# Halo values of a linear-attention layer in four column groups of TensorE, with weights that aren't split

## The edit

The values of the halo tokens are computed in plain float32, from the loaded weights and the float32 window `hw`. Each head has a column group of TensorE of its own: 2 stationary columns, 256 moving ones, and its result in rows 32*head and 32*head+1 of bank 6. The tile `h_st` and the cast that filled it are gone. A raw buffer that held a V unit is now given back when TensorE is done with the unit, and two more raw buffers (at 20480 and 24576) may be used by V units once the last X unit is done. Masks, the halo's keys and their scale follow the new rows. Two semaphores of late loads (`xw_loaded`, `gain_loaded`) become one, `ends_loaded`, awaited once for both.

```diff
@@ -191,6 +191,7 @@
 RAW_SLOTS += [("spare", U["V", KD - 1], NU)] * 2 + [("h", U["xp", XP_LAST], NU)] * 7
 RAW_SLOTS += [(at, U["YT", 0], NU) for at in (0, 4096, 8192, 12288)]
 RAW_SLOTS += [(at, U["YT", 0], NU) for at in (45312, 49408, 53504, 57600, 61696, 65792, 69888, 73984)]
+RAW_SLOTS += [(at, X_END, U["V", KD - 1] + 1) for at in (20480, 24576)]
 RAW = len(RAW_SLOTS)
@@ -240,7 +241,7 @@
             if last[n] is None:
                 return -RAW if RAW_SLOTS[n][1] is None else RAW_SLOTS[n][1]
             u = LOADS[last[n]]
-            return SPLIT_NTH[u] - 5 if u in SPLITS[:5] else taken_at(u)
+            return SPLIT_NTH[u] - 5 if u in SPLITS[:5] else u if WORK[u][0] == "V" else taken_at(u)
         s = min((n for n in range(RAW) if u < RAW_SLOTS[n][2]), key=frees)
         count[s] += 16 * load_parts(WORK[u])
         units[u] = s, count[s], None if last[s] is None else LOADS[last[s]]
@@ -377,7 +377,7 @@
     cum = arena("cum", [P, HEADS, W], F32, 76064)
     wz = arena("wz", [P, HEADS, W], F32, 78144)
     v = arena("v", [P, D], F32, 0)
-    v_h = arena("v_h", [P, D], F32, 4096)
+    v_h = arena("v_h", [P, DV], F32, 4096)
     s_in = arena("s_in", [P, HEADS, DV], F32, 16384)
     hw = arena("hw", [P, KD, W], F32, 83872)
     at_a = arena("at_a", [P, HEADS, P], F32, 8192)
@@ -599,6 +598,9 @@
                 if before in SPLIT_NTH:
                     wait_split(sp, before)
+                    if WORK[before][0] == "V":
+
+                        sp.wait_ge(unit_done, before + 1)
                 elif before is not None:
                     sp.wait_ge(unit_done, before + 1)
@@ -711,7 +713,7 @@
                                                     base=-base, pattern=[[-1, PRE]], channel_multiplier=1))
             order.after(nc.gpsimd.memset(halo_ok[:, :], 1.0))
-            for base in (1, 3):
+            for base in (1, 33, 65, 97):
                 order.after(nc.gpsimd.affine_select(out=halo_ok[:, :], in_=halo_ok[:, :], compare_op=ALU.not_equal, fill=0.0,
                                                     base=-base, pattern=[[256, W]], channel_multiplier=1))
             nc.gpsimd.memset(f32(later_st[:, :]), 0.0).then_inc(setup, 1)
@@ -1131,12 +1133,12 @@
                        ident[:, :].unsqueeze(1).broadcast_to([P, PRE - 1, P]), ALU.mult)
                     tt(diag[:, PRE, :], x_rs[:, S - OWN:], ident[:, :], ALU.mult)
                     tt(diag[:, 0, 0:P - L0], x_rs[:, 0:P - L0], ident[:, L0:], ALU.mult)
-                    after(tt(diag[:, PRE + 1, 0:HK].rearrange("p (a b) -> p a b", b=HALO),
-                             x_rs[:, S - W:S - OWN].unsqueeze(1).broadcast_to([P, 2, HALO]),
-                             ident[:, 0:HK].rearrange("p (a b) -> p a b", b=HALO), ALU.mult))
+                    after(tt(diag[:, PRE + 1, 0:HEADS * HALO].rearrange("p (a b) -> p a b", b=HALO),
+                             x_rs[:, S - W:S - OWN].unsqueeze(1).broadcast_to([P, HEADS, HALO]),
+                             ident[:, :].rearrange("p (a b) -> p a b", b=32)[:, :, 0:HALO], ALU.mult))
                     nc.vector.tensor_reduce(rs_col[:, 1:PRE + 1], diag[:, 1:PRE + 1, :], AX.X, ALU.add)
                     nc.vector.tensor_reduce(rs_col[:, 0:1], diag[:, 0, 0:P - L0], AX.X, ALU.add)
-                    nc.vector.tensor_reduce(rs_col[:, PRE + 1:PRE + 2], diag[:, PRE + 1, 0:HK], AX.X, ALU.add).then_inc(rs_col_ready, 1)
+                    nc.vector.tensor_reduce(rs_col[:, PRE + 1:PRE + 2], diag[:, PRE + 1, 0:HEADS * HALO], AX.X, ALU.add).then_inc(rs_col_ready, 1)
                 elif name == "zmin":
                     dve.wait_ge(z_abs, n + 1)
                     if n == 4:
@@ -1241,9 +1243,6 @@
             for j in range(PRE):
                 need(U["X", j])
-            dve.wait_ge(xg_split, KD + 1)
-            nc.vector.tensor_copy(h_st[:, :, :].rearrange("p k (a b) -> p a k b", a=2),
-                                  f32(h[:, :, :, W0:W0 + HALO])).then_inc(h_copied, 1)
             for d in range(KD):
                 dve.wait_ge(kx_rounded, d + 1)
                 stt(kx_lo[:, d, :], ps[:, d, :], col(A_NORM + d), f32(kx_hi[:, d, :]), ALU.mult,
@@ -1267,9 +1266,9 @@
                 cols = slice(half * HALF, (half + 1) * HALF)
                 ts(v[:, cols], ps[:, 4 + half, :], rs_col[:, PRE:PRE + 1], None, ALU.mult).then_inc(v_ready, 1)
             dve.wait_ge(v_zeroed, 1)
-            for half in range(2):
-                cols = slice(half * HALF, (half + 1) * HALF)
-                ts(v_h[0:HK, cols], ps[0:HK, 6 + half, :], rs_col[0:HK, PRE + 1:PRE + 2], None, ALU.mult).then_inc(v_ready, 1)
+            for hd in range(HEADS):
+                rows = slice(32 * hd, 32 * hd + HALO)
+                ts(v_h[rows, :], ps[rows, 6, 0:DV], rs_col[rows, PRE + 1:PRE + 2], None, ALU.mult).then_inc(v_ready, 1)
             out_to = {"G": sg, "LG": lg, "GA": m_a, "GB": tb}
@@ -1302,7 +1301,8 @@
                     for hd in range(HEADS):
                         dve.wait_ge(at_done, hd + 1)
                         nc.vector.copy_predicated(at_a[:, hd, :], own, ps[:, 2 + hd, 0:P]).then_inc(at_masked, 1)
-                        nc.vector.copy_predicated(at_h[:, hd, :], halo, ps[:, 2 + hd, 256:256 + W]).then_inc(at_masked, 1)
+                        rows = slice(32 * hd, 32 * hd + HALO)
+                        nc.vector.copy_predicated(at_h[rows, hd, :], halo[rows, :], ps[rows, 2 + hd, 256:256 + W]).then_inc(at_masked, 1)
                 elif name == "omean":
                     dve.wait_ge(ssq_done, 1)
                     mean_square(o_ms[:, :, :].rearrange("p (a h) t -> p a (h t)", a=2), ps[:, 2:4, 0:2 * W], DV, "o")
@@ -1657,14 +1656,12 @@
                         pe.wait_ge(kx_split, 4 + half + 1)
                     product(ps[:, 4 + half, :], *hx(k, W0 + HALO, P), *weights(U[step], half * HALF, HALF),
                             k == 0, k == KD - 1)
-                pe.wait_ge(h_copied, 1)
-                for half in range(2):
-                    if k == 0:
-                        pe.wait_ge(kx_split, 6 + half + 1)
-                    w_hi, w_lo = weights(U[step], half * HALF, HALF)
-                    halo = h_st[:, k, :]
-                    mm(ps[0:HK, 6 + half, :], halo, w_hi, start=k == 0, stop=False)
-                    last = mm(ps[0:HK, 6 + half, :], halo, w_lo, start=False, stop=k == KD - 1)
+                if k == 0:
+                    pe.wait_ge(kx_split, 7)
+                for hd in range(HEADS):
+                    rows = slice(32 * hd, 32 * hd + HALO)
+                    last = mm(ps[rows, 6, 0:DV], hw[:, k, 0:HALO], raw(U[step])[:, hd * DV:(hd + 1) * DV], start=k == 0,
+                              stop=k == KD - 1, tile_position=(0, 32 * hd))
                 last.then_inc(unit_done, 1)
             def gate(unit, b, k):
@@ -1748,13 +1745,13 @@
                 elif name == "ot":
                     pe.wait_ge(at_masked, 2 * HEADS)
-                    pe.wait_ge(v_ready, 4)
+                    pe.wait_ge(v_ready, 2 + HEADS)
                     for hd in range(HEADS):
                         for d in range(2):
                             dst = ps[:, 2 + hd, d * W:(d + 1) * W]
                             vals = slice(hd * DV + d * P, hd * DV + (d + 1) * P)
                             mm(dst, s_in[:, hd, d * P:(d + 1) * P], qk[:, hd, :], start=True, stop=False)
-                            mm(dst, v_h[:, vals], at_h[:, hd, :], start=False, stop=False)
+                            mm(dst, v_h[:, d * P:(d + 1) * P], at_h[:, hd, :], start=False, stop=False)
                             last = mm(dst[:, HALO:], v[:, vals], at_a[:, hd, :], start=False, stop=True)
                         last.then_inc(o_done, 1)
                 elif name == "ssq":
```

More of the change, by code:

```diff
@@ L331, in build @@
     pick_r = place("pick_r", [P, PRE], F32R)
-    h_st = place("h_st", [P, KD, HK], F32R)
     x_rs = place("x_rs", [P, S])
@@ L471, in build @@
     qk_ready = sem("qk_ready")
-    h_copied = sem("h_copied")
     cum_ready, wexp, hw_ready = sem("cum_ready"), sem("wexp"), sem("hw_ready")
@@ L490, in build @@
     m_ready = sem("m_ready")
-    xw_loaded, gain_loaded = sem("xw_loaded"), sem("gain_loaded")
+    ends_loaded = sem("ends_loaded")
     x2_squared, x2_summed, h2_ready = sem("x2_squared"), sem("x2_summed"), sem("h2_ready")
@@ L771, in _ @@
                     pool.wait_ge(unit_done, U["xp", XP_LAST] + 1)
-                    pool.dma_start(xw[:, :, :], xT[:, :, W0:TW].rearrange("k p t -> p k t")).then_inc(xw_loaded, 16)
-                    pool.dma_start(gain_row[:, :], final_norm.partition_broadcast(P)).then_inc(gain_loaded, 16)
+                    pool.dma_start(xw[:, :, :], xT[:, :, W0:TW].rearrange("k p t -> p k t")).then_inc(ends_loaded, 16)
+                    pool.dma_start(gain_row[:, :], final_norm.partition_broadcast(P)).then_inc(ends_loaded, 16)
                 else:
@@ L1362, in _ @@
```

(3 more changed lines are left out.)

## The computation

```python
h = rms_norm(x, attn_norm)
p = h @ w_in              # q, k, v, g, f_low, x_lru, lru_gate, gate_a, gate_b
gk = log_sigmoid(f_low @ gla_wf2 + gla_bf2) / 16
o = gla_chunked(q, k, v, gk)        # 4 heads, dk 128, dv 256: o_t = q_t S_t,
                                    # S_t = diag(exp(gk_t)) S_{t-1} + k_t^T v_t
y_a = (rms_norm(o, gla_onorm) * silu(g)) @ gla_wo
y_b = (rg_lru(causal_dwconv(x_lru)) * gelu(lru_gate)) @ lru_wo
x = x + (sigmoid(gate_a) * y_a + sigmoid(gate_b) * y_b) @ w_out
u = causal_dwconv(rms_norm(x, ffn_norm) @ ffn_wup)          # width 3
x = x + (gelu(u_gate) * u_val) @ ffn_wdown
return rms_norm(x, final_norm)      # 1024 tokens, D_MODEL 1024, float32
```

## Where the time went without the edit

| what | value |
|---|---|
| time, median of 3 runs | 581.27 us (580.64 to 581.57) |
| the profiled execution | 579.75 us, its span 578.0 us |
| spans of the eight cores | 570.3 to 578.0 us |
| busy share: TensorE / VectorE / ScalarE / GpSimd | 96% / 65% / 49% / 8% |
| granted TensorE clock, 139 to 170 us | 1.00 of full speed |
| 139 to 170 us: TensorE / VectorE / ScalarE busy | 30.44 / 24.02 / 13.92 us |
| 330 us to the end: TensorE busy | 240.25 of 248.00 us |

### One profiled run, no edit

The page is one execution under the profiler, slowest core; times in us unless marked ns, Lnnn a source line. Parts: engine busy times, 40 slices in busy tenths (PEclk is TensorE's granted clock), DMA queues, the critical chain, the costliest instruction groups (busy, mean ns, idle before and its releaser), DMA issues.

```text
span 578.0 us, 8871 instructions; the slowest of 8 cores (570.3 to 578.0 us)
## 1 busy us (share of the span) xinstructions
PE 552.4 (96%) x3423; PEld 480.0 (83%) x3423; DVE 375.4 (65%) x616; ACT 280.4 (49%) x389; POOL 43.8 (8%) x93
## 2 busy tenths in 40 slices
PE   2989999999999999999899999999999999999995
PEld 2858689788778889788687788888999999999994
DVE  2787863326955548085949979992772477767775
ACT  4666753126432233176546591945623454444445
POOL 5043000001000000202100002120000000000000
PEclk9999999999999999999899999999999999999999
DMA  7652418203331316646623127879999999999920
GB/s 215 211 196 88 148 36 265 100 1 109 109 145 58 115 37 178 191 170 156 171 70 110 48 60 215 312 114 232 368 336 333 323 333 334 327 329 335 338 93 36
DMA packets 40383, 106.15 MB, mean 184 GB/s; under 512 B 9379, under 2 KB 15011, under 8 KB 40342
## 3 DMA queue, kind: packets, MB, share of 16 engines
q1 hardware_dynamic: 36950, 97.97, 52.1%
q0 software_dynamic: 3392, 7.62, 6.4%
HBM read 98.50 MB, written 0.52 MB: 171 GB/s over the span
## 4 chain that ended last, share of the span: by engine, by line
PE 77%; DMA 10%; DVE 6%; ACT 2%; issue 2%; SPq 2%; POOL 0%; DVEq 0%; ACTq 0%
PE ps L1471 29%; PE ps L1437 13%; PE ps L1438 13%; PE ps L1439 13%; DMA stack<-xc_lo 4%; DMA x_T<-xT 4%; PE ps L1687 3%; DMA w_raw<-wts 2%; PE ps L1682 2%; DVE w_lo L1061 1%; DVE x_sq L1101 1%; SPq L657 1%; DVE conv L1193 1%; SPq L645 1%; ACT lw L972 0%
## 5 line engine op out<-in xcount | busy, mean ns | idle before, releaser
L1471 PEld LDWEIGHTS ps<-h,w_raw 128*128 128x128 f32 x768 | 89.0, 190 | 1.7
L1471 PE MATMUL ps<-h,w_raw 128*128 128x130 f32 x768 | 89.3, 274 | 0.0
L799 ACT ACTIVATE w_hi<-w_raw 128x1024 fp32r<-128x1024 f32 (+2 forms) x55 | 54.6, 998 | 64.5 <-PE ps L1439 42.2
L1471 PEld LDWEIGHTS ps<-hw,w_raw 128*128 128x128 f32 x688 | 79.5, 190 | 2.3 <-DVE m_a L1292 0.7
L1471 PE MATMUL ps<-hw,w_raw 128*128 128x130 f32 x688 | 80.7, 275 | 0.5 <-DVE m_a L1292 0.5
L1061 DVE TENSOR_TENSOR w_lo<-w_raw,w_hi 128x1024 fp32r<-128x1024 f32 (+1 forms) x47 | 58.4, 1248 | 34.1 <-ACT w_hi L799 34.0
L1437 PE MATMUL ps<-h,w_hi 128*128 128x512 f32 x176 | 70.3, 399 | 1.0 <-DVE h L1095 1.0
L1438 PE MATMUL ps<-h,w_hi 128*128 128x512 f32 x176 | 69.4, 394 | 0.0
L1439 PE MATMUL ps<-h,w_lo 128*128 128x512 f32 x176 | 69.3, 394 | 0.0
L1193 DVE SCALAR_TENSOR_TENSOR conv<-x_at,prm,conv 128x1023 f32<-128x1023 f32 (+2 forms) x33 | 42.3, 1282 | 4.8 <-ACT conv L894 4.0
L1437 PEld LDWEIGHTS ps<-h,w_hi 128*128 128x128 f32 x176 | 33.1, 188 | 9.3 <-issue 1.7
(11 more groups left out here) (281 smaller groups left out, 1054.0 us busy)
## 6 DMA issues: line engine op xcount, KB each, us to landing
w_raw<-wts SPq DMA_DIRECT2D x157, 512.0 KB, 18.4
x_T<-xT SPq DMA_DIRECT2D x7, 513.0 KB, 15.5
w_raw<-xrow SPq DMA_DIRECT2D x7, 512.0 KB, 5.3
stack<-xc_hi POOLq DMA_DIRECT2D x16, 160.0 KB, 6.1
w_raw<-wts SPq DMA_DIRECT2D x11, 128.0 KB, 11.3
w_raw<-wts SPq DMA_DIRECT2D x32, 40.0 KB
stack<-xc_lo POOLq DMA_DIRECT2D x8, 160.0 KB, 7.8
rest_r<-mixed POOLq DMA_DIRECT2D x8, 160.0 KB, 3.1
```

Of the source, the lines that this page charges most:

```text
L799: fn(hi[:, cols], raw(v)[:, cols], ACT.Copy).then_inc(w_rounded, 1)
L1471: return mm(ps[:, bank, 0:W], raw(u)[:, at:at + P], x_part, start=start, stop=stop)
```

## Timing with the edit

New time over old: 1.0053, so slower.

The kernel after the change takes 584.85 us (median of 6 runs) against 581.19 us before, run beside it; the ratio is 1.0053, 95% interval 1.0034 to 1.0072. It is slower by half a per cent, about 3 us. One of the six runs (594.55 us) was disturbed and is left out of the ratio.

What follows compares the result with a forecast made beforehand. VectorE's chain was taken to bound most of the value stage, so of 1.6 to 3.2 us less TensorE work only units 0, 6 and 7 count, 0.6 to 1.2 us; forecast 580.4 us, 0.9 us less, range 578.9 to 585.0 us.

Steps and rivals of the forecast that it cites:

- the four column groups run side by side: Value stage, halo part of each unit: about 0.44 us plus 0.1 to 0.3 us for the tiled layout, against 0.93 us.
- The feared other case: Value stage: groups run one after another, 1.77 us against 0.93 us a unit, 6.7 us over eight; kernel about 586 us.
- VectorE's chain takes up what units 1 to 5 save: Value stage, 141.81 to 161.18: the chain runs through VectorE, so shortening units 1 to 5 only lengthens TensorE's wait.
- the gain counts once the path is clear: Units 0, 6 and 7 count, 0.6 to 1.2 us; TensorE is nearly full behind the stage, so the gain should last.
- the sentence on the load of xp6: Behind the value stage: the load that landed at 165.10 should, with two more raw buffers, be issued no later.

## Review

### Why the prediction was wrong

The forecast was 580.4 us, 0.9 us faster; measured were 584.85 against 581.19 us, 0.53% slower (0.34% to 0.72%). The time lies just inside the stated range, up to 585.0 us, and that is luck: the upper end stood for column groups that run one after another, and they don't.

**The main cause** is a raw weight buffer that is given back later. The halo matmuls now read the unsplit weights, so each of the eight weight units of the value stage (V0 to V7) holds its buffer until TensorE is done with it, where before it was free once VectorE had split it. The unit that TensorE takes behind V7, xp6, loads into the buffer of V6. Its load now starts at V6's end, 3.7 us behind V6's start, and needs 3.3 us, and the high and low parts that are made from it 2.4 us more; V7 covers only 3.55 us of that. TensorE stands idle for 2.3 us and starts xp6 9.34 us behind V6 instead of 7.57 us. The held buffers put alone into the kernel before made it slower by the same share (583.24 us, ratio 1.0050), and issuing xp6's load ahead of xp8's, so that it takes V5's buffer, turned the whole change into a gain (579.96 us, ratio 0.9973, interval 0.9951 to 0.9995).

**A second cost hangs on the first.** Behind the idle wait the granted clock halves for 3.4 us on four of eight cores, and xp6 takes 12.8 us there instead of 11.2 us. With nine matmuls added behind V7, so that TensorE was busy through the same wait, no core showed it, and xp6 took 11.1 to 11.2 us on all. The page "TensorE: Matmul & The Clock Gate" of the Trainium skill, Part 1, says that a hardware block sets the clock by how busy the engine has been; these traces agree, with half clock on four cores behind the idle wait and on none behind the filled one. Since the kernel's time is that of the slowest core, half of the cores are enough. On such a core the stages add up: 1.8 us for the wait and 1.7 us for xp6 (1.5 to 1.6 us of it for the clock), less 0.4 us gained ahead of V6, is 3.1 us; 0.53% of 581 us is 3.1 us. That these agree so closely is partly chance, since the slowest core of the profiled execution lost 4.8 us in all, 2.7 us of it far behind these stages, where nothing ties it to the change. The part of the clock is shown in the stage, but not in the whole: with the wait filled the kernel took 582.54 us, with a ratio of 1.0051 to the kernel before.

**A third cost was seen and not tested.** The two added buffers go to V3 and V4, and V3's load may start only with the end of the stage before. In the kernel with the buffers alone V0 to V6 took 24.2 us instead of 23.4 us on two of eight cores, and ScalarE waited 1.7 to 1.8 us for this load there; on the other six it had no such wait.

**Point by point.**

- That the four column groups run side by side and cost 0.44 us plus 0.1 to 0.3 us a unit held, at the upper end: the halo part of a unit takes 0.55 us and going in and out some 0.2 us, 0.74 us together in place of 0.93 us. With xp6's load out of the way V6 and V7 take 7.09 us instead of 7.57 us, 0.28 us less for V6 and 0.18 us for V7, against 0.2 to 0.4 us forecast. The feared other case, one group after the other with 586 us, didn't happen, though the time came near it for another reason. (Its four times 0.44 us are 1.76 us, not 1.77 us.)
- That VectorE's chain takes up what units 1 to 5 save held: TensorE's waits for low parts within the V units grew from 0.6 us to about 2 us. V0 to V6 became only 0.37 us shorter, and 0.30 us of that is V0 itself.
- That the gain counts once the path is clear held: with xp6's load issued ahead of xp8's the kernel gained 0.27%, about 1.6 us with an interval of 0.3 to 2.8 us, against a forecast of 0.6 to 1.2 us. From V0 to the end of xp6 the medians of the cores account for about 0.6 us.
- The step that failed was the sentence on the load of xp6, that with two more buffers it "should be issued no later". The two new buffers may hold V units only, and in the order of the loads they go to V3 and V4. The load of xp8 comes ahead of xp6's in the order and takes V5's buffer, so xp6 is left with V6's, the one that the change frees 3.7 us later. Already before, that load was what ScalarE waited 4.8 us for, and VectorE had the low part ready at 167.4 us, 1.4 us before TensorE took it: that was all the slack there was against 3.7 us of delay. A wait of 2.3 us, which the forecast put at nothing, stood in its place.
- The clock wasn't in the forecast at all. Had the wait been seen, the half clock behind it, 1.5 to 1.6 us on four cores, would still have been missing.

### What to carry to other kernels

When a change makes a later reader hold a buffer, follow each buffer to the load that takes it next, by the order in which loads are issued and not by the order of use, and set the delay against the slack of that load. More buffers help only the loads that can take them. Price a TensorE wait of a few microseconds in a kernel that is otherwise busy at more than its own length, for the half clock that can follow on some cores.

### What the runs showed of the hardware

- Four column groups of 2 stationary columns each, into the same PSUM bank, took 0.55 us for what stands as four plain float32 matmuls of 256 columns. One after another they would take 1.76 us; this is an estimate, by columns, from the 0.224 us that one of 130 columns took. Going in and out of the groups cost about 0.1 us each way.
- A wait of 2.1 to 2.7 us, on all eight cores, was followed by 3.4 us at half clock (1.2 in place of 2.4 GHz) on four cores of eight and by none on the others; the core with the longest wait, 2.7 us, had none. With the buffers alone in the kernel before, the wait was 1.8 to 2.0 us, and it was five of eight.
- In the kernels with held buffers xp6 to G3 took 11.24 us also without half clock, against 11.11 to 11.14 us before; this 0.1 us wasn't looked into.
- With the new buffers the load of V3 may start only with the end of the X stage. On the slowest core after the change it took 3.67 us and landed 0.85 us after ScalarE was free for it; the longest such wait seen was 1.8 us, with a load of 4.62 us. What that costs wasn't tried by itself.
